# Hybrid DeltaNet trunk layer on one core: the GpSimd work of a head is gated on other events, one set of ScalarE copies comes a level later, and three projection matmuls move from the start of a head to its end

## The chip, the cores and the metric

One core of a Trainium2 chip runs the whole kernel. The metric is the device time of one execution in microseconds (us). Engines are named as the profile names them: PE (TensorE matmul), PEld (its weight loads), DVE (VectorE), ACT (ScalarE), POOL (GpSimd), SP (SyncE, which issues most transfers).

## The reference, cut to what matters

One trunk layer on 128 context and 1024 latent tokens of 1024 channels: a modulated norm, one combined projection, two mixers side by side, a merge, an output projection, then sixteen experts of which each picks its tokens. The change touches only the second mixer, the bidirectional gated DeltaNet with 8 heads of 128 channels. For each head and direction it forms, in chunks, a triangular matrix and solves with it:

```python
lmat = jnp.where(strict, jnp.einsum('bhnck,bhnsk->bhncs', k_beta, k) * decay, 0.0)
a = lmat + jnp.eye(CHUNK, dtype=jnp.float32)
...
sol = lax.linalg.triangular_solve(a, rhs, left_side=True, lower=True, unit_diagonal=True)
u, w = sol[..., :DV], sol[..., DV:]
attn = jnp.einsum('bhnck,bhnsk->bhncs', q, k) * decay
...
def step(S, inp):
    u_c, w_c, q_c, k_c, attn_c, d_c = inp
    v_new = u_c - jnp.einsum('bhck,bhkv->bhcv', w_c, S)
    o_c = (jnp.einsum('bhck,bhkv->bhcv', q_c, S)
           + jnp.einsum('bhcs,bhsv->bhcv', attn_c, v_new))
    S = S * d_c[..., None, None] + jnp.einsum('bhck,bhcv->bhkv', k_c, v_new)
    return S, o_c
```

## The kernel before, in words

The kernel is written engine by engine, each with its own instruction stream and explicit semaphores (`sem(name)`, `wait_ge`). After a prologue come eight heads, seven in a loop and the last written out. The tokens of a head are nine tiles of 128, handled in three groups `g` of three tiles. Chunks here are 128 tokens. One head goes through these stages:

- **Start.** ACT evacuates the last projection unit of the head before (`evac("end2")`), applies SiLU to k, squares it (L916, L917) and signals `sq_ready`; then come two more SiLUs and a table load (L923). PE meanwhile does projection matmuls (`fill("start")`, L755), then waits for `scan_done` and `sq_ready` and sums the squares with a matrix of ones (L759, stage "nk"). ACT takes logarithm and exponential of those sums (L929, L931), DVE scales k (L1064, L1065).
- **Triangles.** PE transposes q, k and v and forms k k^T and k q^T (L764, L773, L781). DVE multiplies k k^T with the masked decays into `Yf[d]` (L1079), adds both directions into `both` (L1086, semaphore `triangles`), and copies the innermost entries into `up_turned` and `low_turned` (L1091, semaphore `X_init`). Then it multiplies q into the decay rows (L1095, L1096). POOL overwrites the diagonals of `Yf` with -1 (L1233, semaphore `nl_masked`).
- **Six levels** (`LEVELS`, block sizes 2 to 64; here numbered 0 to 5) invert the triangles by doubling. In a level PE makes products Z (L796) and, from level 1, transposes of `up` (L788), group after group, then products P (L796). Per group ACT copies Z and the transpose out of PSUM (L970) and keeps the old `low` (L973). DVE then runs, in this order: join(0), low(0), join(1), up(0), low(1), join(2), up(1), low(2), up(2), where join is L1105 (reads PSUM), low is L1112 and up is L1117 (both read SBUF only). From level 1 a tap of the convolution of the next head follows (L1047 or L1049). PE's Z of the next level waits for low(g), its transpose for up(g), each of the same group. After level 5 a stage X transposes `low` and `up` once more, then come "res" and "fix" (L796 again).
- **Work of ACT and POOL beside the levels.** ACT's `halves(n)` (L965) rounds group n of `Yf` to f16 into `nL`, one each in groups 0 and 1 of levels 0, 1, 2. POOL makes `nLlo[d] = Yf[d] - nL[d]` (L1241), which "res" needs, and `attnT[d] = kq * dm[d]` (L1244), which the scan needs. Their gates are the ends of levels: up(2) of level 1 for `nLlo[0]`, of level 2 for `attnT[0]`, of level 3 for `nLlo[1]`, of level 4 for `attnT[1]`.
- **Scan.** Nine tiles in sequence in both directions at once (L845, L854, L865 to L870), then a norm and three transposes (L889).

**Fills.** The projections of the next head, of its gates and of two side tiles are 18 units of eight matmuls (`ORDER`; `ORDER_LAST` has 21), with 512 columns, or 128 columns for units whose name ends in 0. Each f32 matmul shows as two records of L610. They are spread over the head by a table, `FILLS`: so many after each stage, one after each group of a level, one per place of the scan, and what is left at `end2`. ACT evacuates a unit (L641) at the place where the table says that it is complete. Per head there are 144 matmuls whatever the table says; a smaller number at "start" shifts every later place by as many matmuls and leaves more for `end2`.

Of the kernel before, what the change touches and what calls it, by code (L numbers as in the profile page):

```python
# [19 lines left out]
P = 128  # L20
# [28 lines left out]
LEVELS = (2, 4, 8, 16, 32, 64)  # L49
# [29 lines left out]
def build(nc, a, out_p, out_s, out_sf, out_sb, dbg=None, stop=99):  # L79
    ctx = ExitStack()  # L80
    with ctx:
        sems = {}

        def sem(name):
            if name not in sems:
                sems[name] = ctx.enter_context(nc.semaphore(name))
            return sems[name]
# [67 lines left out]
        qT, kT, vT, gateT = qkvg  # L155
# [5 lines left out]
        dm, kq = [v3(x) for x in dm_flat], [v3(x) for x in kq_flat]  # L161
# [366 lines left out]
        def drained_sem(d, name):  # L528
            return sem(f"drained{d}_{'dve' if (d, name) in BY_DVE else 'act'}")

        def drained_count(h, d, name, g):
            mine = [n for n in USES[d] if ((d, n) in BY_DVE) == ((d, name) in BY_DVE)]
            return h * (3 * len(mine)) + 3 * mine.index(name) + g + 1
# [6 lines left out]
        def all_drained(eng, h, d, name):  # L540

            eng.wait_ge(drained_sem(d, name), drained_count(h, d, name, 2))

        def alone(eng):

            eng.sem_inc(sem("waits_kept"), 1)
# [9 lines left out]
        ORDER = ("q1", "q0", "v0", "k0", "g0", "A0", "B0", "q2", "v1", "v2", "k1", "k2", "g1", "g2", "A1", "A2", "B1", "B2")  # L556
        ORDER_LAST = ("g1", "g0", "A0", "B0", "g2", "A1", "A2", "B1", "B2") + tuple(f"{x}{i}" for x in "CDEF" for i in range(3))

        FILLS = {"start": 6, "nk": 5, "qT": 16, "kk": 16, "Y20": 8, "Y21": 8, "Y22": 2, "X0": 1, "X1": 1, "X2": 1, "res": 2, "fix": 4, "end1": 6}
        FILLS |= {f"{x}{b}_{g}": 1 for b in LEVELS for x in "ZP" for g in range(3)}  # L560
        FILLS |= {f"scan{t}{x}": 1 for t in range(1, NT) for x in "abc"}
        PLACES = ["start", "nk", "qT", "kk", "Y20", "Y21", "Y22"] + [f"{x}{b}_{g}" for b in LEVELS for x in "ZP" for g in range(3)] + ["X0", "X1", "X2", "res", "fix"]
        PLACES += [f"scan{t}{x}" for t in range(1, NT) for x in "abc"] + ["end1", "end2"]

        def units_until(order, place):

            if place == "end2":
                return len(order)
            return sum(FILLS[p] for p in PLACES[:PLACES.index(place) + 1]) // KD

# [176 lines left out]
        def body_pe(pe, h, last_h=False):  # L747
# [3 lines left out]
            def fill(place):  # L751
                for _ in range(FILLS.get(place, UNITS_MAX * KD)):
                    next(side_work, None)
# [138 lines left out]
        def changed(h, lv, g):  # L892
            return 3 * (len(LEVELS) * h + lv) + g + 1

        def flat(x, g):
            return x[:, 3 * g:3 * g + 3, :].rearrange("p t c -> p (t c)")

        def body_act(act, h, last_h=False):
            order = ORDER_LAST if last_h else ORDER

            def evac(place):
                for name in units_of(order, place):
                    evac_unit(act, h, order, name)
# [57 lines left out]
            def halves(n):  # L961

                d, g = n // 3, n % 3
                act.wait_ge(sem("nl_masked"), 6 * h + n + 1)
                nc.scalar.activation(flat(nL[d], g), flat(Yf[d], g), ACT.Copy).then_inc(sem("nL_ready"), 1)  # L965

            def copy(d, name, dst, g, dt=F32):
                filled(act, h, d, name, g)
                src = TRI[d][g] if dt == F32 else TRI[d][g].bitcast(dt)
                nc.scalar.activation(flat(dst, g), src[:, 0:384], ACT.Copy).then_inc(sem(f"drained{d}_act"), 1)  # L970

            def keep(g):
                nc.scalar.activation(flat(low_old, g), flat(low, g), ACT.Copy).then_inc(sem("low_kept"), 1)  # L973
# [7 lines left out]
            for lv, b in enumerate(LEVELS):  # L981
                for g in range(3):
                    copy(0, f"Z{b}", Zc, g)
                    if lv > 0:
                        copy(1, f"X{b}", up_turned, g, F16)
                        keep(g)
                    evac(f"Z{b}_{g}")
                    if lv < 3 and g < 2:
                        halves(2 * lv + g)
                for g in range(3):  # L990
                    evac(f"P{b}_{g}")
            for g in range(3):
# [227 lines left out]
        def body_pool(pool, h):  # L1220

            for d in range(2):
                sgn = 1 - 2 * d
                pool.wait_ge(sem("decay_exp"), 2 * h + d + 1)
                alone(pool)
                nc.gpsimd.affine_select(out=dm[d], in_=dm[d], compare_op=ALU.is_ge, fill=0.0, base=0,
                                        pattern=[[0, NT], [sgn, P]], channel_multiplier=-sgn).then_inc(sem("decay_masked"), 1)

            for d in range(2):
                for g in range(3):  # L1230
                    pool.wait_ge(sem("X_init"), 6 * h + 6)
                    alone(pool)
                    nc.gpsimd.affine_select(out=Yf[d][:, 3 * g:3 * g + 3, :], in_=Yf[d][:, 3 * g:3 * g + 3, :], compare_op=ALU.not_equal, fill=-1.0, base=0,  # L1233
                                            pattern=[[0, 3], [-1, P]], channel_multiplier=1).then_inc(sem("nl_masked"), 1)


            all_drained(pool, h, 1, "kq")
            for d in range(2):
                pool.wait_ge(sem("up_changed"), changed(h, 1 + 2 * d, 2))
                pool.wait_ge(sem("nL_ready"), 6 * h + 3 * d + 3)  # L1240
                nc.gpsimd.tensor_tensor(nLlo[d], Yf[d], nL[d], ALU.subtract).then_inc(sem("nLlo_ready"), 1)  # L1241
                pool.wait_ge(sem("up_changed"), changed(h, 2 + 2 * d, 2))
                pool.wait_ge(sem("decay_masked"), 2 * h + d + 1)
                nc.gpsimd.tensor_tensor(attnT[d], kq[1], dm[d], ALU.mult).then_inc(sem("attn_ready"), 1)  # L1244
            for d in range(2):
                pool.wait_ge(sem(f"o_drained{d}"), (h + 1) * NT)
            nc.gpsimd.tensor_tensor(kq[0], kq[0], kq[1], ALU.add).then_inc(sem("o_added"), 1)
            pool.wait_ge(sem("o_added"), h + 1)
            nc.gpsimd.tensor_tensor(kq[1], kq[0], kq[0], ALU.mult).then_inc(sem("o_squared"), 1)
# [105 lines left out]
        @block.scalar  # L1355
        def _(act):
            prologue_act(act)
            if stop >= 4:
                with act.Fori(0, H - 1) as h:
                    body_act(act, h)  # L1360
                body_act(act, H - 1, True)
            from_later["scalar"](act)
# [10 lines left out]
        @block.gpsimd  # L1373
        def _(pool):
            if stop >= 4:
                with pool.Fori(0, H) as h:
                    body_pool(pool, h)
            from_later["gpsimd"](pool)
# [915 lines left out]
```

## Time and profile before

| | |
|---|---|
| median of 3 runs | 2535.45 us (2533.46 to 2536.9) |
| the profiled execution, its own time | 2533.46 us |
| its span | 2531.7 us |
| PE busy | 2379.4 us, 94% |
| DVE busy | 1001.7 us, 40% |
| ACT busy | 934.6 us, 37% |
| POOL busy | 289.1 us, 11% |
| chain that ended last | PE 91%, DVE 4%, DMA 2% |
| L610 (projections) | 927.8 us of PE |

The profile comes from one execution of the program on the chip. A timeline row gives start, duration, engine, line, operation, output and input, and how many instructions were merged; in brackets stands the idle time of the engine before it and what ended that. Heads follow each other in about 140.6 us; nearly all rows below are of the third one, which runs from 426.5 to 567.1 us of the span.

### The profile page before, as it was taken

The numbers are of one execution on the slowest core, as the hardware profiler recorded it, in microseconds if no ns is written. First come the engines' busy times: TensorE is split into PE (matmuls) and PEld (weight loads), VectorE is DVE, ScalarE is ACT, GpSimd is POOL, SyncE is SP. The second block draws the span as 40 slices with busy tenths as digits, with TensorE's granted clock in tenths as the row PEclk, the third lists the DMA queues.
The fourth block names the chain that finished last, engine by engine and source line by source line (L and its number), as shares of the span: only waits on it lengthen the run. The fifth ranks groups of instructions, "written<-read, shape, count | busy, mean of one in ns | idle before, by whom it ended". The sixth has DMA issues, their size and how long they took to land.

```text
span 2531.7 us, 39569 instructions
## 1 busy us (share of the span) xinstructions
PE 2379.4 (94%) x14398; PEld 1735.9 (69%) x14398; DVE 1001.7 (40%) x2052; ACT 934.6 (37%) x2443; POOL 289.1 (11%) x196
## 2 busy tenths in 40 slices
PE   6979999999999999999999999829999999999994
PEld 3455656566666656565655554429999999999994
DVE  2447574756657575744424422750001000100012
ACT  3154555546364555555421113312232222223212
POOL 0012220302121221201100000000100110101000
PEclk9989999999999999999999999859999999999997
DMA  9511212120211212021343312267887888688864
GB/s 330 217 47 36 67 26 77 26 63 15 59 44 37 67 36 67 1 77 36 127 159 108 114 69 100 81 220 240 289 298 253 269 291 299 233 289 289 288 226 159
DMA packets 196567, 362.53 MB, mean 143 GB/s; under 512 B 8922, under 2 KB 70311, under 8 KB 193355
## 3 DMA queue, kind: packets, MB, share of 16 engines
q1 hardware_dynamic: 190027, 341.77, 38.8%
q0 software_dynamic: 6400, 18.88, 3.0%
q8 instruction: 90, 1.47, 0.2%
q14 instruction: 50, 0.41, 0.0%
HBM read 319.97 MB, written 40.65 MB: 142 GB/s over the span
## 4 chain that ended last, share of the span: by engine, by line
PE 91%; DVE 4%; DMA 2%; ACT 1%; issue 1%; SPq 0%; POOL 0%; DVEq 0%; ACTq 0%; POOLq 0%
PE bank L610 32%; PE bank L2051 20%; PE bank L2065 10%; PE bank L1486 5%; PE bank L1731 5%; PE bank L796 3%; PE bank L1504 2%; PE bank L788 2%; PE bank L865 1%; PE bank L854 1%; PE bank L870 1%; PE bank L781 1%; PE bank L845 1%; PE bank L869 1%; DMA arena<-in_ada_w 1%
## 5 line engine op out<-in xcount | busy, mean ns | idle before, releaser
L610 PE MATMUL bank<-arena 128*128 128x512 f32 (+1 forms) x2496 | 927.8, 497 | 18.8 <-DMA arena<-in_w_in 16.4
L2051 PE MATMUL bank<-arena 128*128 128x144 f32 x4096 | 513.0, 286 | 5.1 <-ACT arena L2084 5.1
L2051 PEld LDWEIGHTS bank<-arena 128*128 128x128 f32 x4096 | 509.7, 190 | 5.3 <-ACT arena L2084 5.3
L610 PEld LDWEIGHTS bank<-arena 128*128 128x128 f32 x2496 | 375.1, 192 | 174.7 <-issue 171.7
L2133 DVE TENSOR_TENSOR arena<-arena,bank 128x144 f32<-128x144 f32 x128 | 38.9, 304 | 706.8 <-ACT arena L2092 706.8
L2065 PE MATMUL bank<-arena 128*128 128x144 f32 x2048 | 257.2, 286 | 0.7 <-DVE arena L2133 0.7
L2065 PEld LDWEIGHTS bank<-arena 128*128 128x128 f32 x2048 | 253.8, 189 | 1.9 <-DVE arena L2133 0.9
L796 PEld LDWEIGHTS bank<-arena 128*128 128x128 f16 x1296 | 98.3, 98 | 169.3 <-issue 156.2
L970 ACT ACTIVATE arena<-bank 128x384 f16<-128x384 f16 (+1 forms) x360 | 160.1, 496 | 139.7 <-PE bank L796 101.5
L2092 ACT ACTIVATE arena<-bank 128x144 f32<-128x144 f32 x128 | 37.3, 291 | 464.4 <-PE bank L2051 464.4
L641 ACT ACTIVATE arena<-bank 128x512 f32<-128x512 f32 (+1 forms) x156 | 76.7, 492 | 251.3 <-PE bank L610 251.0
L1049 DVE SCALAR_TENSOR_TENSOR arena<-arena 128x1156 f32<-128x1156 f32 x96 | 136.2, 1419 | 1.7 <-issue 1.3
L1731 PE MATMUL bank<-arena 128*128 128x512 f32 x288 | 130.2, 605 | 1.7 <-DVE arena L1641 1.7
L1105 DVE CAST_PREDICATED arena<-arena,bank 128x384 f16<-128x384 uint32 x144 | 79.7, 553 | 119.4 <-PE bank L796 119.2
L1486 PE MATMUL bank<-arena 128*128 128x384 f32 x384 | 124.6, 485 | 1.3 <-DVE arena L1196 1.3
L796 PE MATMUL bank<-arena 128*128 128x128 f16 x1296 | 123.5, 219 | 0.7 <-ACT arena L970 0.4
L1486 PEld LDWEIGHTS bank<-arena 128*128 128x128 f32 x384 | 72.5, 189 | 53.2 <-DVE arena L1196 1.6
L1112 DVE COPY_PREDICATED arena<-arena 128x384 f16<-128x384 uint32 x144 | 100.6, 699 | 7.0 <-ACT arena L973 0.9
L1731 PEld LDWEIGHTS bank<-arena 128*128 128x128 f32 x288 | 54.2, 193 | 65.7 <-issue 65.6
L2097 ACT ACTIVATE arena<-bank,arena 128x128 f32<-128x128 f32 x128 | 47.1, 368 | 136.9 <-PE bank L2065 136.9
L1003 ACT ACTIVATE arena<-bank,arena 128x128 f32<-128x128 f32 x144 | 53.5, 371 | 106.1 <-PE bank L854 106.1
L1162 DVE SCALAR_TENSOR_TENSOR arena<-arena,bank 128x128 f32<-128x128 f32 x128 | 44.7, 349 | 98.0 <-PE bank L870 98.0
(274 smaller groups left out, 2666.0 us busy)
## 6 DMA issues: line engine op xcount, KB each, us to landing
arena<-in_exp_w_gate SPq DMA_DIRECT2D x32, 2048.0 KB, 10.2
arena<-in_exp_w_up SPq DMA_DIRECT2D x32, 2048.0 KB, 15.7
arena<-in_exp_w_down SPq DMA_DIRECT2D x32, 2048.0 KB, 10.9
arena<-in_w_in SPq DMA_DIRECT2D x52, 512.0 KB, 5.2
arena<-in_ada_w SPq DMA_DIRECT2D x24, 1024.0 KB, 7.4
side_dram<-arena SPq DMA_DIRECT2D x20, 576.0 KB, 3.2
arena<-side_dram SPq DMA_DIRECT2D x20, 576.0 KB, 3.9
arena<-g_dram SPq DMA_DIRECT2D x16, 576.0 KB, 4.8
```

Source lines behind the costliest of these rows:

```text
L610: ins = nc.tensor.matmul(unit_bank(order, name)[:, 0:n], w[:, k, :], hT3[:, k, at:at + n], start=(k == 0), stop=(k == KD - 1))
L641: nc.scalar.activation(dst, bank[:, 0:n], ACT.Copy).then_inc(sem("pj_drained"), 1)
L796: last = nc.tensor.matmul(TRI[d][g][:, i * P:(i + 1) * P], lhs[:, 3 * g + i, :], rhs[:, 3 * g + i, :], start=(n == 0), stop=(n == len(term ...
L970: nc.scalar.activation(flat(dst, g), src[:, 0:384], ACT.Copy).then_inc(sem(f"drained{d}_act"), 1)
L1003: nc.scalar.activation(scan[:, 2, d, :], TRI[d][1][:, 0:P], ACT.Copy, scale=tab["kd"][:, ti, bass.ds(h + d * H, 1)])
L1049: ins = nc.vector.scalar_tensor_tensor(conv_to[j][:, 0:CW], raw[j][:, tap:tap + CW], w, conv_to[j][:, 0:CW], ALU.mult, ALU.add)
L1105: nc.vector.copy_predicated(up[:, 3 * g:3 * g + 3, :], masks[:, 0, lv + 1, :].unsqueeze(1).to_broadcast([P, 3, P]), TRI[1][g][:, 0:384].re ...
L1112: nc.vector.copy_predicated(low[:, 3 * g:3 * g + 3, :], rows, up[:, 3 * g:3 * g + 3, :]).then_inc(sem("low_changed"), 1)
L1486: last = nc.tensor.matmul(banks[n % RING][:, 0:CH], w_dn[half][:, k, col:col + P], bT3[:, k, c * CH:(c + 1) * CH], start=(k == 0), stop=(k ...
L1731: last = nc.tensor.matmul(banks[2 * (i % 2) + half][:, 0:512], mixT3[:, k, t * P:(t + 1) * P], w_outs[:, k, half * 512:(half + 1) * 512], ...
L2051: last = nc.tensor.matmul(banks[3 + f % 2][:, m * CAP:(m + 1) * CAP], w_unit[2 * half + m][:, k, col:col + P], xsT[:, k, :], start=(k == 0 ...
L2065: last = nc.tensor.matmul(banks[5 + dt % 2][:, 0:CAP], w_unit[4 + half][:, k, col:col + P], hid[:, k, :], start=(k == 0), stop=(k == KD - 1))
```

## The change

The start fill is three matmuls instead of six. `halves` runs in levels 1, 2 and 3 instead of 0, 1 and 2. POOL's diagonal writes wait for `both` of their own group instead of for all of `X_init`. POOL's four long operations are gated on join(2) of a level (semaphore drained by DVE for P4, P16, P32 and P64, so levels 1, 3, 4 and 5) instead of up(2), and come in the order `nLlo[0]`, `nLlo[1]`, `attnT[0]`, `attnT[1]`.

```diff
-        FILLS = {"start": 6, "nk": 5, "qT": 16, "kk": 16, "Y20": 8, "Y21": 8, "Y22": 2, "X0": 1, "X1": 1, "X2": 1, "res": 2, "fix": 4, "end1": 6}
+        FILLS = {"start": 3, "nk": 5, "qT": 16, "kk": 16, "Y20": 8, "Y21": 8, "Y22": 2, "X0": 1, "X1": 1, "X2": 1, "res": 2, "fix": 4, "end1": 6}
...
                     evac(f"Z{b}_{g}")
-                    if lv < 3 and g < 2:
-                        halves(2 * lv + g)
+                    if lv in (1, 2, 3) and g < 2:
+                        halves(2 * (lv - 1) + g)
...
             for d in range(2):
                 for g in range(3):
-                    pool.wait_ge(sem("X_init"), 6 * h + 6)
+                    pool.wait_ge(sem("triangles"), 8 * h + g + 6)
                     alone(pool)
...
-            all_drained(pool, h, 1, "kq")
             for d in range(2):
-                pool.wait_ge(sem("up_changed"), changed(h, 1 + 2 * d, 2))
+                all_drained(pool, h, 1, f"P{LEVELS[1 + 2 * d]}")
                 pool.wait_ge(sem("nL_ready"), 6 * h + 3 * d + 3)
                 nc.gpsimd.tensor_tensor(nLlo[d], Yf[d], nL[d], ALU.subtract).then_inc(sem("nLlo_ready"), 1)
-                pool.wait_ge(sem("up_changed"), changed(h, 2 + 2 * d, 2))
+            for d in range(2):
+                all_drained(pool, h, 1, f"P{LEVELS[4 + d]}")
                 pool.wait_ge(sem("decay_masked"), 2 * h + d + 1)
+                all_drained(pool, h, 1, "kq")
                 nc.gpsimd.tensor_tensor(attnT[d], kq[1], dm[d], ALU.mult).then_inc(sem("attn_ready"), 1)
```

## Rows read from the trace of the kernel before

**Rows 1.** Busy time by stretch, third head: length, then each engine's busy us.

```profile
426.50:567.10 140.60, 139.89 (x783) 87.39 (x782) 87.12 (x170) 75.34 (x192) 26.87 (x14) 1.00 0.16 47
```

**Rows 2.** Timeline of PE at the start of the third head.

```profile
425.48 5.41 PE L610 MATMUL bank<-arena 128*128 128x512 f32 x12 [0.15 <-issue]
430.73 2.10 PE L759 MATMUL bank<-arena 128*128 128x128 f32 x6
```

**Rows 3.** Timeline of ACT at the same place.

```profile
427.80 1.04 ACT L917 ACTIVATE arena<-arena 128x1024 f32<-128x1024 f32 x1
...
432.45 1.52 ACT L929 ACTIVATE arena<-bank,arena 128x128 f32<-128x128 f32 x3
```

**Rows 4.** Timeline of PE in the first head, after its wait for weights.

```profile
142.12 7.76 PE L610 MATMUL bank<-arena 128*128 128x512 f32 x12 [16.45 <-DMA arena<-in_w_in]
```

**Rows 5.** Timeline of all engines at the start of the last head.

```profile
1127.80 5.32 PE L610 MATMUL bank<-arena 128*128 128x512 f32 x12
...
1129.01 1.04 ACT L917 ACTIVATE arena<-arena 128x1024 f32<-128x1024 f32 x1
```

**Rows 6.** Timeline of DVE, end of level 2: join(2), up(1), low(2), up(2), tap.

```profile
478.21 0.55 DVE L1105 CAST_PREDICATED arena<-arena,bank 128x384 f16<-128x384 uint32 x1
478.68 0.56 DVE L1117 COPY_PREDICATED arena<-arena 128x384 f16<-128x384 uint32 x1
479.14 0.56 DVE L1112 COPY_PREDICATED arena<-arena 128x384 f16<-128x384 uint32 x1
479.85 0.56 DVE L1117 COPY_PREDICATED arena<-arena 128x384 f16<-128x384 uint32 x1
480.32 1.42 DVE L1049 SCALAR_TENSOR_TENSOR arena<-arena 128x1156 f32<-128x1156 f32 x1
```

**Rows 7.** Timeline of POOL, levels of the third head.

```profile
451.43 5.20 POOL L1233 TENSOR_SCALAR_AFFINE_SELECT arena<-arena 128x384 f32<-128x384 f32 x6 [6.30 <-DVE arena L1091]
...
480.49 3.73 POOL L1244 TENSOR_TENSOR arena<-arena 128x1152 f32<-128x1152 f32 x1 [4.30 <-DVE arena L1117]
488.24 3.33 POOL L1241 TENSOR_TENSOR arena<-arena 128x1152 f16<-128x1152 f32 x1 [4.01 <-DVE arena L1117]
495.58 3.73 POOL L1244 TENSOR_TENSOR arena<-arena 128x1152 f32<-128x1152 f32 x1 [4.01 <-DVE arena L1117]
```

**Rows 8.** Timeline of POOL, last head, where no taps run.

```profile
1190.83 2.22 POOL L1241 TENSOR_TENSOR arena<-arena 128x1152 f16<-128x1152 f32 x1 [34.32 <-DVE arena L1117]
1197.06 2.62 POOL L1244 TENSOR_TENSOR arena<-arena 128x1152 f32<-128x1152 f32 x1 [4.01 <-DVE arena L1117]
```

**Rows 9.** Timeline of DVE: low(0) of levels 3 and 5.

```profile
483.34 1.30 DVE L1112 COPY_PREDICATED arena<-arena 128x384 f16<-128x384 uint32 x1
...
497.91 1.82 DVE L1112 COPY_PREDICATED arena<-arena 128x384 f16<-128x384 uint32 x1
```

**Rows 10.** Timeline of PE, level 3 (Z of groups 0 and 1, transpose of group 2), level 4, "res".

```profile
478.39 0.34 PE L796 MATMUL bank<-arena 128*128 128x128 f16 x3
...
479.65 0.33 PE L796 MATMUL bank<-arena 128*128 128x128 f16 x3
...
481.07 0.33 PE L788 MATMUL bank<-arena 128*128 128x128 f16 x3
...
485.41 0.34 PE L796 MATMUL bank<-arena 128*128 128x128 f16 x3
...
504.46 1.70 PE L796 MATMUL bank<-arena 128*128 128x128 f16 x27
```

**Rows 11.** Timeline of DVE in the triangles stage.

```profile
446.90 1.49 DVE L1086 TENSOR_TENSOR arena<-arena 128x384 f16<-128x384 f32 x3
448.30 2.90 DVE L1091 COPY_PREDICATED arena<-arena 128x384 f16<-128x384 uint32 x6
451.12 0.28 DVE L1095 TENSOR_TENSOR arena<-arena 128x128 f32<-128x128 f32 x1
...
452.65 1.22 DVE L1096 TENSOR_TENSOR arena<-arena 128x1024 f32<-128x1024 f32 x1
```

## The prediction

> **What bounds the kernel.** I read the page first (PE is 94% busy and 91% of the chain), then busy time by stretch for one head: of its 140.60 us PE is busy 139.89 [rows 1]. So a head takes as long as PE's own work and its few stalls; an edit that removes no PE work can win at most those stalls, and it loses whatever new wait it puts into PE. The change adds and removes no instruction. I therefore read the timelines of PE, ACT, DVE and POOL at the places that it touches, and ask only: where does PE wait now, and where will it wait then?
>
> **Start fill, 6 to 3.** Six matmuls take 430.73 - 425.48 = 5.25 us; the nk matmuls follow without a gap [rows 2]. Of 512-column matmuls (12 records in 5.41 us, the last overlapping) one costs 0.86 us, so three take 2.58 us, and without other waits nk would begin at 428.15. But it needs `sq_ready`, and ACT's squaring ends at 428.84 [rows 3]; with the 0.2 us that a semaphore and a weight load take, nk begins at about 429.05. That is 0.9 us of idle PE. It can't be won back before: ACT's SiLU and squaring start after the evacuation of the last unit of the head before, which hangs on PE's last projection matmul, and end2 gets exactly the three matmuls that start loses. Nor does the earlier nk help: ACT takes its result only at 432.45, after two SiLUs and a table load that do not move [rows 3]. The idle time is new in heads 2 to 7. In the first head PE comes late, after 16.45 us of waiting for weights [rows 4], and ACT has long finished. In the last, three matmuls from 1127.80 end at 1130.38 and the squaring ends at 1130.05 [rows 5]: no idle. Sum: 6 x 0.9 = 5.4 us. Bounds: 0, if the later fills absorb it (they can only if PE stalls there on something that does not shift), and 6 x 1.1.
>
> After that, the levels come some 1.7 us earlier in relation to the head and end2 is longer by as much: no difference in the sum. Units now become complete at the end of the nk, qT, kk, Y20 and Y21 fills; the evacuations wait up to 0.7 us longer for PE there (three matmuls of a quarter of 0.86 us), on an ACT that idles for most of the head (75.34 of 140.60 us busy [rows 1]). I cost that at nothing; if the cover went, PE would wait for a bank, at most that 0.7 us per head.
>
> **`halves` a level later.** An ACT copy of about 0.5 us goes from groups 0 and 1 of level 0 to the same groups of level 3. For `nLlo[0]` the third copy now stands in the first group of level 2, where the fifth stood, so its start stays where it is. For `nLlo[1]` all are done early in level 3, before its gate. Zero.
>
> **Diagonals of `Yf` earlier.** POOL may now ask from about 447.5 instead of 451.4. Six of these operations took 5.20 us [rows 7]. I read this as 2.4 us of blocking until DVE's last L1096 ended at 453.87 [rows 11], and 2.8 us of their own, 0.46 us each. DVE's rows from 446.90 on overlap each other by some 0.08 us without any gap, and a POOL instruction that was pending from 451.43 did not get between L1096 and the next L1095. So POOL will wait from 447.5 to 453.9 and finish as before. Zero; the upper bound is POOL getting in at each boundary: six operations of 0.46 us ahead of `X_init`, which PE needs at that moment, 2.8 us per head.
>
> **POOL's gates: what happens now.** POOL and DVE exclude each other for operations that read two SBUF operands. The trace shows both sides. L1244 takes 2.62 us and L1241 2.22 us where DVE is free [rows 8], but 3.73 and 3.33 us when they meet a tap [rows 7]: the tap ends at 480.32 + 1.42 = 481.74 [rows 6], and 480.49 + 3.73 - 2.62 = 481.60. And low(0) of the next level takes 1.30 us in level 3 and 1.82 us in level 5, the row of level 4 lying between, instead of 0.56; it ends 0.42 us after POOL does (484.22 and 484.64, 499.31 and 499.73) [rows 6, 7, 9], while joins, which read PSUM, are never longer. What that costs PE: a level without it is 485.41 - 478.39 = 7.02 us, a group of X 1.25. From 478.39 to "res" at 504.46 are 26.07 us [rows 10], ideal 3 x 7.02 + 3 x 1.25 = 24.81. So PE loses 1.26 us per head now.
>
> **And then.** The new gate, join(2), ends in the middle of DVE's run: in level 2 it ends at 478.76, up(1) is already running, low(2) follows it with overlap until 479.70, and up(2) starts at 479.85, after a true gap of 0.15 us, because it waits for low(2)'s semaphore [rows 6]. A POOL operation pending since 478.9 is therefore blocked until low(2) ends and then, I take it, gets in: the port is free and DVE has nothing issued. up(2) then waits for the whole operation. In times after the level's first Z (level 2 began 7.02 before 478.39, at 471.37): low(2) ends at 8.33, POOL starts 0.14 before that end (the same 481.74 - 481.60), at 8.19, and ends at 10.41 (L1241) or 10.81 (L1244); up(2) ends 0.42 later, at 10.83 or 11.23, not at 9.04. PE's transpose of group 2 runs at 7.02 + (481.07 - 478.39) = 9.70 [rows 10]; with 0.15 us from up(2) to it, it goes to 10.98 or 11.38. Stalls: 1.28 us once (level 3, `nLlo[1]`) and 1.68 us twice (levels 4 and 5, `attnT`), 4.64 us per head. `nLlo[0]` is gated by its ACT copy and stays. What is late next: the tap, which ends about 1.8 or 2.2 us later, while PE's P and so join(0) are late by the stall too; nothing more. The low(0) blockage is gone: -1.26.
>
> Sum for a head of the loop: 4.64 - 1.26 = 3.38, times 7 = 23.7 us. In the last head there is no tap, yet the same gap; there I take 4.3, since little is lost there now, so little is saved. With the start: 23.7 + 4.3 + 5.4 = 33.4 us. Against the profiled execution's own 2533.46 us (span 2531.7 plus 1.8) that gives 2566.9; that execution is the fastest of three, 2 us under the median, which is less than I can tell. I say 2567.
>
> What the gap does is not shown by any row before. The bounds: POOL never gets in until the tap is over (rival 1), or gets in already between overlapping instructions (rival 2). I take the gap as open since all the blocked cases seen had no gap.
>
> The Trainium skill (SBUF — State Buffer, Who interferes with whom) says that a DVE instruction with two SBUF inputs contends with a GpSimd instruction that reads SBUF, and that whoever issues first has the shared pair for the whole instruction. The stretched low(0) agrees: 1.30 to 1.82 us and always to 0.42 us after POOL's end [rows 9]. By this rule POOL, issued long before up(2), would win the gap, which is the forecast's 2567; a rule by which DVE kept the pair through its run would give rival 1.
>
> **Rival 1: POOL does not get the gap, and the gates change nothing or help.** Then POOL waits through up(2) and the tap, as it does now after up(2). `nLlo[1]` meets level 4's low(0) for 0.4 us instead of 0.8, `attnT[0]` sits where `attnT[1]` sat but in a chain that is 0.8 us earlier, and costs PE about 0.3 us; `attnT[1]` runs beside "res", where DVE reads PSUM, and is due only at the scan 8 us later. PE keeps 1.0 us per head of the 1.26: -7. With the start's +5.4 that is -1.6: 2532, no change to be told. For it: never a POOL operation inside DVE's run so far. Against it: never one pending at a gap. Decides: whether L1117's maximum (0.57 us now) stays.
>
> **Rival 2: POOL gets in between overlapping instructions.** Then low(2) is blocked as well (stalls about 0.35 us more each, 7 us in all) and the diagonals go ahead of `X_init` (up to 2.8 us per head, 20 us): about 2590. Against it: the first diagonal, blocked until 453.9 [rows 7, 11].
>
> **Rival 3: faster.** Rival 1 with the start's idle absorbed, because `sq_ready` comes earlier than I count or later stalls shrink: -7, so 2526. Place: nk of heads 2 to 7; it decides if L759 starts less than 0.3 us after the third matmul.
>
> **Chances.** Forecast 0.60, rival 1 0.22, rival 2 0.06, rival 3 0.12. A measurement tells about 0.2% (5 us) from no change. Slower by more: 0.60 + 0.06 + 0.02 of rival 1 = 0.68; within: 0.20; faster: 0.12. The forecast's own range is 2555 to 2578 (stalls between one less per head and 0.35 more each). The range for 8 in 10 has to take in rival 1: 2530 to 2578.
>
> **What would show it.** L1117: three per head of 2.4 to 2.9 us, at up(2) of levels 3, 4 and 5; L1112 back at 0.56 in levels 4 and 5; POOL L1241 and L1244 starting before low(2) and ending after it by 2.2 and 2.6 us; PE's wait at L788 for L1117 up from tenths to 1.3 and 1.7 us; L759 0.9 us after L610; L1233's first instruction about 6.4 us long. If L1117 stays at 0.56, the step with the gap is wrong.

## The result, and the profile after

The changed kernel took 2576.96 us (2576.8 to 2578.41, 4 runs) beside 2535.32 us before: a ratio of 1.0166, 95% interval 1.0148 to 1.0183, or 41.6 us slower. The forecast was 2567, so the direction and the rough size held; the time lies 1 us inside the upper end of the stated range of 2530 to 2578. The profiled execution took 2576.94 us, 43.5 us over the one before.

Busy time by stretch for the third head after the change, in the columns of [rows 1]:

```profile
437.02:583.21 146.19, 139.94 (x783) 87.11 (x781) 93.20 (x169) 75.22 (x191) 23.53 (x14) 1.00 0.15 45
```

PE works as long as before (139.94 against 139.89 us), but the head takes 146.19 us: 5.6 us of new waits in each. DVE is "busy" for 6 us more, though it does nothing more. That is the first sign of instructions that are held: in these rows an instruction that has to wait for POOL counts as busy while it waits.

The end of level 3 in the timeline of DVE after (join(2), up(1), low(2), up(2), tap), to be read against [rows 6], with the low(2) of levels 4 and 5:

```profile
495.01 0.55 DVE L1105 CAST_PREDICATED arena<-arena,bank 128x384 f16<-128x384 uint32 x1
495.47 0.55 DVE L1117 COPY_PREDICATED arena<-arena 128x384 f16<-128x384 uint32 x1
495.94 2.58 DVE L1112 COPY_PREDICATED arena<-arena 128x384 f16<-128x384 uint32 x1
498.67 0.56 DVE L1117 COPY_PREDICATED arena<-arena 128x384 f16<-128x384 uint32 x1
499.15 1.42 DVE L1049 SCALAR_TENSOR_TENSOR arena<-arena 128x1156 f32<-128x1156 f32 x1
...
504.49 2.98 DVE L1112 COPY_PREDICATED arena<-arena 128x384 f16<-128x384 uint32 x1
...
513.33 2.98 DVE L1112 COPY_PREDICATED arena<-arena 128x384 f16<-128x384 uint32 x1
```

The same stretch of POOL, the diagonals and then the four long operations (against [rows 7]):

```profile
458.41 4.58 POOL L1233 TENSOR_SCALAR_AFFINE_SELECT arena<-arena 128x384 f32<-128x384 f32 x6 [2.55 <-DVE arena L1086]
483.31 2.67 POOL L1240 TENSOR_TENSOR arena<-arena 128x1152 f16<-128x1152 f32 x1 [20.32 <-ACT arena L965]
495.72 2.39 POOL L1240 TENSOR_TENSOR arena<-arena 128x1152 f16<-128x1152 f32 x1 [9.73 <-DVE arena L1105]
504.27 2.78 POOL L1245 TENSOR_TENSOR arena<-arena 128x1152 f32<-128x1152 f32 x1 [6.16 <-DVE arena L1105]
513.03 2.87 POOL L1245 TENSOR_TENSOR arena<-arena 128x1152 f32<-128x1152 f32 x1 [5.98 <-DVE arena L1105]
```

`nLlo[1]` asks at 495.72, while up(1) runs (495.47 to 496.02). low(2) starts in the record at 495.94, but ends at 498.52, 0.41 us after POOL does (498.11): it was held for the whole operation. POOL itself is hardly stretched (2.39 against 2.22 us alone [rows 8]), so it had the port from about 495.9, the end of up(1). So low(2) is the instruction held, not up(2).

What PE makes of it: Z of group 0 in level 4, its Z and transpose of group 2, the Z of group 2 in level 5, the transpose of group 2 in stage X, and "res" (against [rows 10]):

```profile
495.20 0.33 PE L796 MATMUL bank<-arena 128*128 128x128 f16 x3
...
498.59 0.34 PE L796 MATMUL bank<-arena 128*128 128x128 f16 x3 [0.71 <-DVE arena L1112]
499.30 0.34 PE L788 MATMUL bank<-arena 128*128 128x128 f16 x3 [0.36 <-DVE arena L1117]
...
507.53 0.35 PE L796 MATMUL bank<-arena 128*128 128x128 f16 x3 [1.21 <-DVE arena L1112]
...
516.37 0.34 PE L788 MATMUL bank<-arena 128*128 128x128 f16 x3 [1.12 <-DVE arena L1112]
...
518.18 2.22 PE L796 MATMUL bank<-arena 128*128 128x128 f16 x36
```

From level 4's first Z to "res" are 22.98 us. Two levels of 7.02 and three groups of 1.25 make 17.79, so PE loses 5.19 us there. Before it was 19.05 - 17.79 = 1.26 us [rows 10]. The bracketed idle times are smaller than the losses, since two PE rows without a wait between them overlap in the record by some 0.16 us, and a wait first uses up that overlap.

The two other places. First DVE's triangles stage (against [rows 11]), then PE's first transpose of that stage, then PE at the start of the head (against [rows 2]):

```profile
457.63 1.81 DVE L1086 TENSOR_TENSOR arena<-arena 128x384 f16<-128x384 f32 x3
459.36 4.50 DVE L1091 COPY_PREDICATED arena<-arena 128x384 f16<-128x384 uint32 x6
```

```profile
461.16 0.51 PE L788 MATMUL bank<-arena 128*128 128x128 f16 x6 [1.03 <-DVE arena L1091]
```

```profile
435.73 2.74 PE L610 MATMUL bank<-arena 128*128 128x512 f32 x6
439.55 1.75 PE L759 MATMUL bank<-arena 128*128 128x128 f32 x5 [1.08 <-ACT arena L917]
```

The diagonals did get in between DVE's instructions: L1086 and L1091 took 1.81 and 4.50 us in place of 1.49 and 2.90, and PE now waits 1.03 us for `X_init`. The start costs 1.08 us of idle PE, as the bracket says (439.55 - 435.73 less three matmuls of 0.86 makes 1.24).

### The profile page after: what moved, and what is told of

Its sections match the earlier page's. It is cut to its first block, busy times and chain, and to the rows that moved or that the text cites. A ratio compares the mean times of both kernels' runs of the same rounds, so it can differ in the third digit from the quotient of the medians.

```text
span 2575.2 us, 39585 instructions
## 1 busy us (share of the span) xinstructions
PE 2382.1 (93%) x14398; PEld 1735.0 (67%) x14398; DVE 1052.7 (41%) x2052; ACT 933.4 (36%) x2443; POOL 268.0 (10%) x196
## 4 chain that ended last, share of the span: by engine, by line
PE 84%; DVE 9%; issue 3%; ACT 2%; DMA 2%; DVEq 0%; SPq 0%; POOL 0%; ACTq 0%; POOLq 0%
PE bank L610 27%; PE bank L2052 20%; PE bank L2066 10%; PE bank L1487 5%; PE bank L1732 5%; DVE arena L1112 3%; PE bank L1505 2%; PE bank L796 2%; PE bank L865 1%; PE bank L854 1%; PE bank L870 1%; PE bank L788 1%; PE bank L845 1%; PE bank L869 1%; DVE arena L1117 1%
## 5 line engine op out<-in xcount | busy, mean ns | idle before, releaser
L610 PE MATMUL bank<-arena 128*128 128x512 f32 (+1 forms) x2496 | 927.3, 497 | 17.8 <-DMA arena<-in_w_in 16.2
L610 PEld LDWEIGHTS bank<-arena 128*128 128x128 f32 x2496 | 374.6, 192 | 169.9 <-issue 168.0
L796 PE MATMUL bank<-arena 128*128 128x128 f16 x1296 | 124.4, 220 | 16.2 <-DVE arena L1112 15.3
L1112 DVE COPY_PREDICATED arena<-arena 128x384 f16<-128x384 uint32 x144 | 135.6, 942 | 7.0 <-DVE arena L1105 0.9
L788 PE MATMUL bank<-arena 128*128 128x128 f16 x648 | 65.2, 219 | 25.7 <-DVE arena L1117 9.4
```

What stands on the lines that cost most here:

```text
L610: ins = nc.tensor.matmul(unit_bank(order, name)[:, 0:n], w[:, k, :], hT3[:, k, at:at + n], start=(k == 0), stop=(k == KD - 1))
L788: last = nc.tensor.transpose(TRI[d][g].bitcast(F16)[:, i * P:(i + 1) * P], src[:, 3 * g + i, :], ident_h)
L796: last = nc.tensor.matmul(TRI[d][g][:, i * P:(i + 1) * P], lhs[:, 3 * g + i, :], rhs[:, 3 * g + i, :], start=(n == 0), stop=(n == len(term ...
L1112: nc.vector.copy_predicated(low[:, 3 * g:3 * g + 3, :], rows, up[:, 3 * g:3 * g + 3, :]).then_inc(sem("low_changed"), 1)
```

## The experiments

In this section "port" theory means: a POOL operation gets the shared port at the first end of a DVE instruction after it asks, and the next DVE instruction with two SBUF operands waits for all of it. I formed it from the profile after the change; the forecast on record had let POOL in only at a gap. The first three kernels each make one part of the change, the fourth only the ACT copies that the second has too; the fifth puts the forecast's own mechanism to the test.

**Start fill alone.**

```diff
-        FILLS = {"start": 6, "nk": 5, ...
+        FILLS = {"start": 3, "nk": 5, ...
```

> Only the start fill goes from six to three, all else as before. Theory start-idle: PE waits for the squaring in heads 2 to 7 by 1.24 us each (0.9 in my forecast), less 0.4 us that the longer end fill gives back at the loop's turn: +5 us over before (4 to 8), L759 with about 1.1 us of PE idle ahead of it in six heads. Rival absorbed: the levels that come 1.7 us earlier win it back, less than 2 us. Rival start-is-all: this edit holds the larger part of the 41.6 us, over 20.

Measured: 2539.19 us beside 2535.80, ratio 1.0013 (1.0004 to 1.0023), +3.4 us. Its L759 waits as in the changed kernel:

```profile
431.52 2.18 PE L759 MATMUL bank<-arena 128*128 128x128 f32 x6 [1.08 <-ACT arena L917]
```

The idle time is real and small; it isn't the larger part. In the trace the third head takes 141.30 us from one L916 to the next (430.12 to 571.42), against 140.55 before (427.58 to 568.13).

**Gates, order and ACT copies, without the other two edits.**

```diff
-                    if lv < 3 and g < 2:
-                        halves(2 * lv + g)
+                    if lv in (1, 2, 3) and g < 2:
+                        halves(2 * (lv - 1) + g)
...
-            all_drained(pool, h, 1, "kq")
...
-                pool.wait_ge(sem("up_changed"), changed(h, 1 + 2 * d, 2))
+                all_drained(pool, h, 1, f"P{LEVELS[1 + 2 * d]}")
...
-                pool.wait_ge(sem("up_changed"), changed(h, 2 + 2 * d, 2))
+            for d in range(2):
+                all_drained(pool, h, 1, f"P{LEVELS[4 + d]}")
```

> Only the gates and the order of POOL's four long operations and the later copies of ACT change; start fill and the diagonals' gate as before. Theory port-at-boundary (POOL takes the port at the first end of a DVE instruction after it asks, and the next DVE instruction that reads two SBUF operands waits for all of it): low(2) takes 2.6 to 3.0 us in levels 3, 4 and 5, PE loses 5.2 us there in place of 1.26, +3.9 us per head, +30 us (27 to 34). Rival copies: the ACT copies in level 3 are the cause, then low(2) stays at 0.56 us and ACT is named before PE's waits.

Measured: 2569.14 us beside 2535.80, ratio 1.0126 (1.0109 to 1.0143), +33.3 us. low(2) of level 3 is held here too (2.59 us), at the same place in DVE's run:

```profile
496.83 0.56 DVE L1117 COPY_PREDICATED arena<-arena 128x384 f16<-128x384 uint32 x1
497.30 2.59 DVE L1112 COPY_PREDICATED arena<-arena 128x384 f16<-128x384 uint32 x1
500.03 0.57 DVE L1117 COPY_PREDICATED arena<-arena 128x384 f16<-128x384 uint32 x1
```

This is four fifths of the loss. The third head takes 144.39 us here (438.79 to 583.18), 3.84 more than before.

**The diagonals' gate alone.**

```diff
-                    pool.wait_ge(sem("X_init"), 6 * h + 6)
+                    pool.wait_ge(sem("triangles"), 8 * h + g + 6)
```

> Only the gate of POOL's diagonals changes (both of the own group in place of X_init). Theory port-at-boundary: diagonals and the DVE instructions L1086 and L1091 alternate, 0.79 us a pair in place of 0.47, the first Y2 transpose waits for DVE about 0.8 to 1.0 us, +7 us (5 to 9). My forecast's step: POOL stays blocked until 453.9 and the time is that of before within 1 us.

Measured: 2542.49 us beside 2535.80, ratio 1.0022 (1.0012 to 1.0032), +6.7 us, where the forecast had nothing. DVE shows the stretch again:

```profile
451.42 1.81 DVE L1086 TENSOR_TENSOR arena<-arena 128x384 f16<-128x384 f32 x3
453.15 4.50 DVE L1091 COPY_PREDICATED arena<-arena 128x384 f16<-128x384 uint32 x6
```

The three parts add up to 3.4 + 33.3 + 6.7 = 43.4 us; together they cost 41.6, and the difference of 1.8 lies inside their intervals. The traces of the third head say it more sharply: 0.75 (start), 3.84 (gates) and 1.02 (diagonals, 432.06 to 573.63) make 5.61 us, and the whole change adds 5.64 (438.14 to 584.34). Nothing else is needed.

**ACT copies alone.**

```diff
-                    if lv < 3 and g < 2:
-                        halves(2 * lv + g)
+                    if lv in (1, 2, 3) and g < 2:
+                        halves(2 * (lv - 1) + g)
```

> From the kernel before, only the six ACT copies go to levels 1, 2 and 3; all gates stay. My forecast's step: nothing, within 1 us of before. Rival: ACT's two copies more in level 3 hold up PE there, then up to 1 us per head, +8 us.

Measured: 2535.59 us beside 2536.55, ratio 0.9998 (0.9988 to 1.0007). The copies cost nothing that can be told (the interval is -3.0 to +1.8 us), so the 33.3 us are those of the gates and the order of the four operations, which were not taken apart.

**Gates at the gap.** As the second kernel, with POOL waiting for low(2):

```diff
-                all_drained(pool, h, 1, f"P{LEVELS[1 + 2 * d]}")
+                pool.wait_ge(sem("low_changed"), changed(h, 1 + 2 * d, 2))
...
-                all_drained(pool, h, 1, f"P{LEVELS[4 + d]}")
+                pool.wait_ge(sem("low_changed"), changed(h, 4 + d, 2))
```

> As e2, but POOL's long operations are gated on low(2) of the same levels in place of join(2), so that they ask when DVE has its true gap of 0.15 us ahead of up(2). Theory port-at-boundary and my forecast's gap agree that up(2) is the one blocked if POOL asks before up(2) starts: L1117 at 2.4 to 3.0 us, PE loses 4.6 us in place of 1.26, +3.4 us per head, +27 us. But the semaphore takes about 0.1 us to reach POOL, so it can come just too late: then up(2) and the tap go first, POOL waits as before the change, and the time is within 5 us of before, or a little below it.

Measured: 2567.95 us (2564.19 to 2568.91) beside 2535.80, ratio 1.0125 (1.0108 to 1.0142). DVE from low(2) of level 3 on, then up(2) and the tap of level 4, then up(2) of level 5:

```profile
493.57 0.56 DVE L1112 COPY_PREDICATED arena<-arena 128x384 f16<-128x384 uint32 x1
494.28 2.58 DVE L1117 COPY_PREDICATED arena<-arena 128x384 f16<-128x384 uint32 x1
...
502.81 0.56 DVE L1117 COPY_PREDICATED arena<-arena 128x384 f16<-128x384 uint32 x1
503.29 3.79 DVE L1049 SCALAR_TENSOR_TENSOR arena<-arena 128x1156 f32<-128x1156 f32 x1
...
511.20 2.96 DVE L1117 COPY_PREDICATED arena<-arena 128x384 f16<-128x384 uint32 x1
```

POOL of the same kernel, at these three places:

```profile
494.21 2.22 POOL L1240 TENSOR_TENSOR arena<-arena 128x1152 f16<-128x1152 f32 x1 [10.60 <-DVE arena L1112]
...
502.83 3.02 POOL L1245 TENSOR_TENSOR arena<-arena 128x1152 f32<-128x1152 f32 x1 [6.39 <-DVE arena L1112]
511.14 2.61 POOL L1245 TENSOR_TENSOR arena<-arena 128x1152 f32<-128x1152 f32 x1 [5.28 <-DVE arena L1112]
```

The levels of the third head show the rule most clearly, and the loop's other heads show the same distances to within 0.01 us. POOL at 494.21 comes 0.07 us before up(2) at 494.28: up(2) is held, 2.58 us. POOL at 502.83 comes 0.02 us after up(2) at 502.81: up(2) runs, POOL takes its turn behind it, and the tap is held for 3.79 us in place of 1.42. POOL at 511.14 comes 0.06 us before up(2): held, 2.96 us. Here who starts first goes first; the changed kernel shows it between overlapping instructions too. The +32 us is 5 above what I worked out, with an interval from 27 to 36. In the trace PE loses 4.88 us from level 4's first Z at 492.84 to "res" at 515.51, where 4.64 had been worked out. The held tap is a cost that I hadn't counted; no kernel sizes it by itself.

**Away from DVE's runs.** If it is POOL's place in the levels that costs, there must be something to win from the kernel before, whose low(0) was held too [rows 9]. Two kernels, built from the one before:

```diff
             for d in range(2):
                 pool.wait_ge(sem("up_changed"), changed(h, 1 + 2 * d, 2))
                 pool.wait_ge(sem("nL_ready"), 6 * h + 3 * d + 3)
                 nc.gpsimd.tensor_tensor(nLlo[d], Yf[d], nL[d], ALU.subtract).then_inc(sem("nLlo_ready"), 1)
-                pool.wait_ge(sem("up_changed"), changed(h, 2 + 2 * d, 2))
+            for d in range(2):
+                pool.wait_ge(sem("up_changed"), changed(h, 5, 2))
                 pool.wait_ge(sem("decay_masked"), 2 * h + d + 1)
```

> From the kernel before: only the two attnT go to up(2) of level 5; nLlo and the ACT copies stay. Theory port: low(0) of level 4 stays stretched (1.42 us, its PE loss in level 4 to 5 of 0.3 us stays), those of levels 3 and 5 return to 0.56, -0.9 us per head, -6.5 us (-5 to -8). Rival as in e5: less than 2 us.

Measured: 2527.67 us beside 2535.96, ratio 0.9965 (0.9951 to 0.9978), -8.3 us: faster than both kernels. PE is busy for 138.98 of the 139.24 us of a head, so hardly more can be won without less PE work. Busy time by stretch, third head:

```profile
427.22:566.46 139.24, 138.98 (x782) 87.29 (x781) 84.65 (x170) 74.93 (x191) 25.72 (x14) 1.00 0.16 47
```

That is 1.4 us per head less, a little more than the 1.26 us that I had put down to held low(0). The one left, in level 4, takes 0.88 us and costs PE nothing:

```profile
491.07 0.88 DVE L1112 COPY_PREDICATED arena<-arena 128x384 f16<-128x384 uint32 x1
```

The second kernel also moves `nLlo` and the ACT copies up into levels 0 and 1:

```diff
-                    if lv < 3 and g < 2:
-                        halves(2 * lv + g)
+                    if lv < 2:
+                        halves(3 * lv + g)
...
-                pool.wait_ge(sem("up_changed"), changed(h, 1 + 2 * d, 2))
+                pool.wait_ge(sem("up_changed"), changed(h, d, 2))
```

> From the kernel before: all six ACT copies in levels 0 and 1, nLlo gated on up(2) of levels 0 and 1, both attnT on up(2) of level 5, so that none of POOL's four operations is running when DVE comes to low(0) or when a PE wait hangs on DVE. Theory port: no L1112 over 0.8 us in heads 1 to 7, PE gets back the 1.26 us per head that it loses to the stretched low(0) of levels 3 to 5, -9 us against before (-6 to -10). Rival: the loss of 1.26 us hangs on something else in these levels (ACT's evacuations, the taps); then less than 2 us are gained. If attnT comes too late for the scan, the time rises.

Measured: 2527.51 us beside 2535.96, ratio 0.9964 (0.9951 to 0.9978). No better than the first: a chain that is no longer held in level 3 reaches level 4 early enough to bear a late low(0) there.

**Why was POOL kept out at 451.4?** The forecast had rested on one place: the first diagonal, pending from 451.43, let L1095 and L1096 of the second direction go ahead [rows 7, 11]. By the rule above it should not have. Five kernels follow, each run once, so only their traces are read and not their times. The first adds a semaphore instruction ahead of each:

```diff
+                alone(dve)
                 nc.vector.tensor_tensor(grow[d][:, 0:CTX], qT[:, 0:CTX], grow[d][:, 0:CTX], ALU.mult)
+                alone(dve)
                 nc.vector.tensor_tensor(grow[d][:, CTX:T], ...
```

> From the kernel before, a semaphore instruction that DVE's sequencer alone handles is put ahead of each L1095 and L1096. Theory queue: POOL was kept out at 451.4 because DVE's next instructions were already handed over; with something between them POOL's first diagonal gets in at an earlier end of L1095 or L1096, is under 2 us long in place of 2.83 and an L1096 grows by 0.3 us. Rival kind: these multiplications of f32 keep the port whatever stands between, and the first diagonal stays at 2.8 us. No effect on the time in either case, as DVE is idle behind them.

The first diagonal stays at 2.83 us, and L1098 (the L1096 of that kernel) at 1.22. The second makes the second direction wait for the first:

```diff
                 dve.wait_ge(sem("grow_exp"), 2 * h + d + 1)
+                if d == 1:
+                    dve.wait_ge(sem("qd_ready"), 2 * h + 1)
```

> From the kernel before, the second direction's L1095 waits for the end of the first direction's L1096, which puts a true gap between them. Both theories of e7 let POOL in at this gap: first diagonal about 1.6 us long in place of 2.83. If it is still 2.8 us, a pending POOL operation does not take even a gap here, and something else holds it. No effect on the time.

Here POOL gets in: the longest diagonal takes 1.50 us, and the last three of DVE's four multiplications (lines 1097 and 1098 of that kernel) show the gap and behind it the holds, 0.42 and 1.54 us where 0.28 and 1.22 are usual:

```profile
452.97 1.22 DVE L1098 TENSOR_TENSOR arena<-arena 128x1024 f32<-128x1024 f32 x1
454.30 0.42 DVE L1097 TENSOR_TENSOR arena<-arena 128x128 f32<-128x128 f32 x1
454.64 1.54 DVE L1098 TENSOR_TENSOR arena<-arena 128x1024 f32<-128x1024 f32 x1
```

The third cuts L1096 into instructions as short as L1086:

```diff
+                for at_, n_ in ((0, 384), (384, 384), (768, 256)):
+                    last = nc.vector.tensor_tensor(grow[d][:, CTX + at_:CTX + at_ + n_], ...
+                last.then_inc(sem("qd_ready"), 1)
```

> From the kernel before, L1096 (1024 columns, f32 out) is cut into 384, 384 and 256 columns, the same sizes as L1086 and L1091, beside which POOL's diagonals got in. Theory length: POOL was kept out by the long instruction or by a short one behind it; now the first diagonal gets in at an end and an instruction of DVE grows. Theory kind: multiplications with f32 output, back to back, keep the port at any length; the first diagonal stays at about 2.8 to 3.1 us. No effect on the time.

Still kept out: the first diagonal takes 3.10 us and no piece is longer than 0.57. The fourth and fifth put six more multiplications ahead, with f16 output (as shown) and, to `attnT[r_ // 3]` in place of `nLlo[r_ // 3]`, with f32 output:

```diff
+            dve.wait_ge(sem("grow_exp"), 2 * h + 1)
+            for r_ in range(6):
+                nc.vector.tensor_tensor(flat(nLlo[r_ // 3], r_ % 3), qT[:, LAT0:LAT0 + 384], kT[:, LAT0:LAT0 + 384], ALU.mult)
```

> From the kernel before, six extra multiplications of 384 columns of q and k (two SBUF operands, f32) stand on DVE between L1091 and L1095, where POOL's diagonals ask; their products go as f16 to a place that POOL overwrites later. Theory output width: with f16 output POOL gets in at the first end, as it did beside L1086, and some of the six take about 0.87 us in place of 0.55. Theory order of arrival alone: what was already running when POOL asked decides, then POOL gets in here as well as in e12. Some 0 to 1 us per head on the time, since DVE is idle behind them.

> As e11, with the same six products as f32, to another place that POOL overwrites later. Theory output width: POOL stays out until the last of the six and the four instructions of L1095 and L1096 have ended, the first diagonal takes about 5.6 us, and none of the six takes more than 0.57 us. Otherwise as e11.

No difference; both keep POOL out for ten instructions, and none of the six is stretched. Timelines of DVE (its line 1095 is the six) and then of POOL, of the kernel with f16 output:

```profile
453.11 2.90 DVE L1095 TENSOR_TENSOR arena<-arena 128x384 f16<-128x384 f32 x6
```

```profile
453.42 8.01 POOL L1236 TENSOR_SCALAR_AFFINE_SELECT arena<-arena 128x384 f32<-128x384 f32 x6 [6.30 <-DVE arena L1091]
```

So length, output width and a semaphore instruction between are ruled out as the cause by themselves. What the runs that kept POOL out have in common is that no instruction in them waits for a semaphore set while the run goes on. The third L1086, L1112 and L1117, ahead of which a pending POOL operation was the first to get in, have such a wait (the tap has none, but it stands behind up(2), which has), and one real wait put into the run let POOL in. Once POOL is in, a missing wait does not keep it out. In the kernel with that wait it took its next turn between L1097 and L1098, two multiplications with no wait between them, and held the second (1.54 us). In the changed kernel the six L1091 take 4.50 us, which is 2.90 and five holds of 0.32 us, though the second of each pair has no wait. So it isn't the kind of instruction either that keeps POOL out. A DVE that hands instructions without waits over ahead of time would fit the first entry; it is a guess, and why the later ones go through would need more. The kernel that would test it, with such waits and no gap, wasn't run.

## Why the prediction was right, and where a step of it failed

- **The bound.** It held. PE's work stayed at 139.9 us per head and every microsecond of the result is a wait put into PE.
- **Start fill.** Right in mechanism: the changed kernel shows PE idle ahead of L759 in six heads, 1.08 us each by the bracket and, in the third head, 1.24 by the start times, for the 0.9 said. The part by itself costs 3.4 us (interval about 1.0 to 5.8), where the sum had 5.4. PE's turn at the loop's end is 0.32 us shorter in the changed kernel (from L889 to L610 0.98 us, 434.75 to 435.73, against 1.30, 424.18 to 425.48), which the sum did not have: 6 x (1.24 - 0.32) = 5.5 is above 3.4, but inside the interval. The 0.75 us by which the third head grew would make 4.5.
- **ACT copies.** Put at nothing, and a ratio of 0.9998 was measured. The moved evacuations and levels show nothing either, as the parts add up.
- **Diagonals.** Wrong. The step "POOL will wait from 447.5 to 453.9 and finish as before" had zero; it costs 6.7 us. POOL asked at 458.41 in the changed kernel, while the second L1086 ran, got in at its end, and then took turns with DVE. The size of 1.03 us per head comes from three holds of 0.32 us, 0.97 in all: the third L1086 and the first two L1091, for which PE's first transpose waits. The bound of 2.8 us had put all six operations ahead of `X_init`.
- **POOL's gates.** The place was right (levels 3, 4 and 5, `nLlo[0]` untouched), and so was the size of a hold (POOL's whole operation, end plus 0.42). Wrong was which instruction is held: "blocked until low(2) ends and then gets in". It got in at the end of up(1), so L1112 was held and not L1117, whose maximum stayed at 0.567 us. By the test that I had named, the step with the gap failed. The changed place costs more, since PE needs low(2) earlier than up(2): 5.19 us in place of 4.64, net 3.93 in place of 3.38 per head. That the two places lie so close in price is luck: the forecast had no reason for it. For the part: 33.3 us measured, 28.0 in the sum.
- **The end value.** 41.6 us against 33.4. The three differences are -2.0 (start), +6.7 (diagonals) and +5.3 (gates), less the 1.8 by which the medians of the parts exceed the whole. So the time came out inside the range although the diagonals and the instruction held were wrong. Rival 2, which had POOL get in between overlapping instructions and got 6 in 100, had the mechanism. It was wrong in that it kept up(2) blocked beside low(2), and its price for the diagonals, 20 us, was three times too high. Rival 1 is out: gated at the gap, POOL took it in both levels in which it was ahead of up(2). Rival 3 is out: L759 starts 1.24 us after the third matmul, not within 0.3, and the start fill costs 3.4 us.
- **The rule of the Trainium skill** (SBUF — State Buffer, Who interferes with whom), that whoever issues first has the shared pair for the whole instruction: the kernel gated at the gap bears it out at its three places, where POOL was 0.07 and 0.06 us ahead and 0.02 us behind. Followed to the letter, it gives what was measured, as POOL issued before low(2) at 495.72 against 495.94. I had let one place in the trace before, at 451.4, overrule it for all back-to-back instructions. The runs after it show that place to be an exception that repeats (first diagonal 2.83, 3.10 and 5.64 us), and it did not carry over to L1086, L1091 and the levels.

## What to carry to other kernels

Where GpSimd and VectorE share work, look for the moment at which a GpSimd operation asks, not only for how long it runs: in the levels here the next VectorE instruction with two SBUF operands that started after it was held for the whole operation, even when POOL was only 0.06 us ahead, and it is the consumer of that instruction that decides the price. Gate such operations on the last instruction of a VectorE run, and best on one that is followed by a stretch where VectorE reads PSUM (here "res" and "fix", -8.3 us), rather than on an event inside the run (+33 us). One instance of an order between two engines is thin ground for a rule; price the case in which it doesn't hold at every place where the change relies on it.

## What was unexpected of the hardware

POOL and DVE alternate once POOL is in: six diagonals beside L1086 and L1091 make a pair every 0.79 us, where DVE alone takes 0.47 and POOL alone 0.52. And a run of ten DVE multiplications without real waits kept a pending POOL operation out for 5.1 us: the first diagonal, from 453.42, takes 5.64 us, of which 0.52 are its own. The cause stays open.
